# One whole block pair in every block-product feed-forward, the last norm by products with ones, and three weight sums by accumulating transfers

**Profiler page.** The page is one execution under the profiler, slowest core; times in us unless marked ns, Lnnn a source line. Parts: engine busy times, 40 slices in busy tenths (PEclk is TensorE's granted clock), DMA queues, the critical chain, the costliest instruction groups (busy, mean ns, idle before and its releaser), DMA issues.

```text
span 1770.0 us, 26240 instructions
## 1 busy us (share of the span) xinstructions
PE 1759.2 (99%) x10680; PEld 1527.0 (86%) x10680; DVE 1295.2 (73%) x1794; ACT 950.3 (54%) x1442; POOL 203.7 (12%) x223
## 2 busy tenths in 40 slices
PE   9999999999999999999999999999999999999998
PEld 7877788999999887787899999977777899999997
DVE  6878568888786765646888787689767487776765
ACT  6645444655555544755465555552567455454454
POOL 0001220110111200002011110103001101111110
PEclk9999999999999999999999999999999999999999
DMA  6221223654545342212364554443221236555442
GB/s 250 72 90 66 71 95 108 155 138 137 143 127 136 89 158 99 96 49 93 98 178 113 154 127 140 111 119 107 73 96 50 103 99 151 135 143 143 109 141 73
DMA packets 61623, 205.19 MB, mean 116 GB/s; under 512 B 7344, under 2 KB 9520, under 8 KB 53184
## 3 DMA queue, kind: packets, MB, share of 16 engines
q1 hardware_dynamic: 38832, 162.55, 27.6%
q0 software_dynamic: 17280, 31.46, 10.0%
q10 hardware_dynamic: 5392, 9.51, 1.7%
HBM read 169.38 MB, written 2.13 MB: 97 GB/s over the span
## 4 chain that ended last, share of the span: by engine, by line
PE 89%; DVE 6%; ACT 3%; issue 1%; DMA 1%; ACTq 0%; DVEq 0%; POOL 0%; SPq 0%
PE ps L1846 31%; PE ps L1497 17%; PE ps L1872 16%; PE ps L1411 6%; PE ps L1536 4%; PE ps L1659 2%; PE ps L1704 2%; PE ps L1556 2%; PE ps L1684 2%; PE ps L1895 2%; DVE WL L2531 1%; PE ps L1743 1%; PE ps L1724 1%; PE ps L1913 1%; ACT WH L1986 1%
## 5 line engine op out<-in xcount | busy, mean ns | idle before, releaser
L1846 PE MATMUL ps<-hH,WH 128*128 128x256 f32 x896 | 253.9, 283 | 0.8 <-ACT held L2063 0.8
L1846 PE MATMUL ps<-hH,WL 128*128 128x256 f32 x896 | 254.0, 283 | 0.0
L1846 PE MATMUL ps<-hL,WH 128*128 128x256 f32 x896 | 253.9, 283 | 0.0
L2553 DVE TENSOR_TENSOR WL<-raw,WH 128x1024 fp32r<-128x1024 f32 x138 | 168.2, 1220 | 113.1 <-ACT WH L1997 113.1
L2531 DVE TENSOR_TENSOR WL<-raw,WH 128x1024 fp32r<-128x1024 f32 (+1 forms) x137 | 167.5, 1260 | 89.3 <-ACT WH L1986 88.9
L1497 PE MATMUL ps<-hH,WH 128*128 128x512 f32 x528 | 208.7, 395 | 0.3 <-DVE WL L2531 0.3
L1497 PE MATMUL ps<-hH,WL 128*128 128x512 f32 x528 | 205.9, 390 | 0.0
L1497 PE MATMUL ps<-hL,WH 128*128 128x512 f32 x528 | 205.9, 390 | 0.0
L3288 POOL DMA_DIRECT2D X<-sq x120 | 104.8, 959 | 866.3 <-ACT sq L2052 864.4
L1846 PE MATMUL ps<-TH,WL 128*128 128x256 f32 x672 | 190.5, 283 | 0.0
L1846 PE MATMUL ps<-TL,WH 128*128 128x256 f32 x672 | 190.4, 283 | 0.0
(11 more groups left out here) (442 smaller groups left out, 3897.7 us busy)
## 6 DMA issues: line engine op xcount, KB each, us to landing
raw<-in_wall SPq DMA_DIRECT2D x166, 512.0 KB, 4.3
raw<-in_wall SPq DMA_DIRECT2D x65, 1024.0 KB, 4.8
X<-sq POOLq DMA_DIRECT2D x120, 256.0 KB, 4.0
bias<-in_bias ACTq DMA_DIRECT2D x12, 256.0 KB, 3.0
raw<-in_wall SPq DMA_DIRECT2D x8, 256.0 KB, 7.0
X<-in_xt SPq DMA_DIRECT2D x8, 256.0 KB, 7.8
CB<-rows ACTq DMA_DIRECT2D x8, 256.0 KB, 3.4
out_y<-X SPq DMA_DIRECT2D x8, 256.0 KB, 2.2
```

The costliest lines, as they stand in the source:

```text
L1846: mm = e.matmul(ps[b][:, 256 * u:256 * u + 256], ww[:, p, 128 * u:128 * u + 128], x, start=(opens and p == 0 and u == 0 and n == 0), stop= ...
L2553: e.tensor_tensor(L, chunk_src(c), H.bitcast(F32), ALU.subtract).then_inc(*mark("wl", "c", c))
```

**Timings so far.**

| | before |
|---|---|
| median of three runs | 1771.16 us |
| profiled execution, its own time | 1771.75 us |
| its span in the trace | 1770.0 us |
| TensorE (PE) busy | 1759.2 us, 99% |
| VectorE (DVE) busy | 1295.2 us, 73% |
| ScalarE (ACT) busy | 950.3 us, 54% |
| GpSimd (POOL) busy | 203.7 us, 12% |
| chain that ended last | PE 89%, DVE 6%, ACT 3%, issue 1%, DMA 1% |
| DVE busy, 880 to 940 us (feed-forward 1, first block steps) | 16.52, 17.58, 18.79 us of each 20 |
| DVE busy, 1420 to 1460 us (feed-forward 2, its one plain pair and first block step) | 16.60, 17.70 us of each 20 |
| sum of weight blocks on DVE (128 x 1024) | 1.22 us each |
| clock granted to TensorE | 1.00 in every slice |

**Reference program.**

```python
def conv_ffn(h, w_up, conv_w, conv_b, w_down):          # layers 0 and 1
    u, g = jnp.split(h @ w_up, 2, axis=-1)
    g = causal_dwconv(g, conv_w, conv_b)                # 3 taps along the tokens
    return (jax.nn.silu(g) * u) @ w_down

h2 = rmsnorm_2(x, norm2_g[l])                           # layer 2
g = jnp.einsum('bsd,df->bsf', h2, w_gate[l])
u = jnp.einsum('bsd,df->bsf', h2, w_up[l])
x = x + jnp.einsum('bsf,fd->bsd', jax.nn.silu(g) * u, w_down[l])
```

**Patch.**

- `WHOLE` goes from (2, 2, 1) to (1, 1, 1): in feed-forwards 0 and 1 the second plain pair becomes a block step (product list `SEQUENCE` from s = 1, as feed-forward 2 has it already).
- The norm `n2` joins `ROW_NORMS`: two products with ones and a reciprocal of the row instead of columns and spreading.
- The weight sums 5, 6 and 3 of the first block step are made by transfers from DRAM by GpSimd's queue, the second and later ones accumulating into the buffer (`wdma`, `wdma3`); sum 3 is made from all four blocks in a third buffer. In feed-forward 2 sum 3 stays on VectorE.
- The taps, silu and gate products of the plain pair of feed-forwards 0 and 1 (`wt0`, `wy0`, `wu0`) move in behind the first block products.
- A few one-time semaphores (`eps`, `KB`, `biasN`) are merged into `set`, which frees some for the new transfers.

```diff
-WHOLE = (2, 2, 1)
+WHOLE = (1, 1, 1)
...
+DMA_SUMS = {5: ("A21", "A22"), 6: ("A11", "A21", "A22"), 3: ("A11", "A21", "A22", "A12")}
+DMA_ROUNDS = (((0, 5, 0), (1, 6, 0)), ((0, 5, 1), (1, 6, 1)), ((1, 6, 2),))
+DMA_AT = {1: 0, 3: 1, 5: 2}
...
+                c["dma"] = s == WHOLE[i] and q in DMA_SUMS and (q != 3 or i < 2)
...
-                    c["place"] = {5: 0, 6: 1, 3: 0, 7: 1}[q]
+                    c["place"] = 2 if q == 3 and c["dma"] else {5: 0, 6: 1, 3: 0, 7: 1}[q]
...
-ROW_NORMS = ("ffn0", "kv", "ffn1")
+ROW_NORMS = ("ffn0", "kv", "ffn1", "n2")
...
+            if m in DMA_AT:
+                put("wdma", WINO_OF[nrm], DMA_AT[m])
...
+        if i < 2:
+            put("wdma3", i)
+        put("row_split", st)
         n = take()
...
+        put("sqrt_table", st)
         whole("g", 0, n)
...
-            put("rstd_first", st, 61)
...
-            whole("g", 1, n)
-            put("rstd_second", st)
+        put("wtS", i, 1)
+        half(1, n, 0)
+        put("row_sums", st, 61 if i == 2 else 60)
+        put("wtL", i, 1)
+        half(1, n, 1)
+        put("row_inverse", st)
...
-            for m in (0, 1):
-                put("wt0", f"g{i}", m)
-            put("wy0", i, 0)
+            if i == 2:
+                for m in (0, 1):
+                    put("wt0", f"g{i}", m)
+                put("wy0", i, 0)
...
+        elif i == 2:
+            later([("wt7", i)], [("wu0", f"u{i}", 0)], [("wu0", f"u{i}", 1)], [("wlast", i, 0)])
         else:
-            later([("wt7", i)], [("wu0", f"u{i}", 0)], [("wu0", f"u{i}", 1)], [("wlast", i, 0)])
+            later([("wt7", i)], [("wt0", f"g{i}", 0), ("wt0", f"g{i}", 1)], [("wy0", i, 0), ("wu0", f"u{i}", 0)],
+                  [("wu0", f"u{i}", 1)], [("wlast", i, 0)])
...
+                elif what == "wdma":
+                    i, r = a
+                    w.wait_ge(*at("out", OUT_OF[i], 0))
+                    for x, pn, n in DMA_ROUNDS[r]:
+                        if n:
+                            w.wait_ge(s_wsum[x] if ev.sems else None, 16 * (len(DMA_SUMS[pn]) * i + n))
+                        y = ROLE[i, DMA_SUMS[pn][n], WHOLE[i]]
+                        src = wall[:, WOFF[y]:WOFF[y + 1]]
+                        if n:
+                            e.dma_start(Wsum[x][:, :], src, accum_op=ALU.add).then_inc(s_wsum[x], 16)
+                        else:
+                            e.dma_start(Wsum[x][:, :], src).then_inc(s_wsum[x], 16)
+
+                elif what == "wdma3":
+                    i = a[0]
+                    w.wait_ge(*at("out", OUT_OF[i], 7))
+                    for n, b in enumerate(DMA_SUMS[3]):
+                        y = ROLE[i, b, WHOLE[i]]
+                        src = wall[:, WOFF[y]:WOFF[y + 1]]
+                        if n:
+                            w.wait_ge(s_wsum[2] if ev.sems else None, 16 * (4 * i + n))
+                            e.dma_start(Wsum[2][:, :], src, accum_op=ALU.add).then_inc(s_wsum[2], 16)
+                        else:
+                            e.dma_start(Wsum[2][:, :], src).then_inc(s_wsum[2], 16)
```

More of the change, by code:

```diff
@@ L178, in chunk_list @@
         for key in dict.fromkeys(SEQUENCE[i]):
-            c = {"key": (i,) + key, "i": i, "sum": None, "unit": None}
+            c = {"key": (i,) + key, "i": i, "sum": None, "unit": None, "dma": False}
             if key[0] == "q":
@@ L227, in raw_read_last @@
         for n, when, key in ([(c["unit"], at, ("wl", "c", x))] if c["unit"] is not None else
-                             [(y, at - 1.5, ("wg", "sum", x)) for y in c["sum"] if not isinstance(y, tuple)]):
+                             [(y, at - 1.5, ("wg", "sum", x)) for y in c["sum"]
+                              if not c["dma"] and not isinstance(y, tuple)]):
             out[n] = max(out.get(n, (-1, None)), (when, key), key=lambda v: v[0])
@@ L368, in conv_ahead @@
                     if CHUNKS[c]["i"] == CHUNKS[n]["i"]:
-                        if CHUNKS[c]["sum"]:
+                        if CHUNKS[c]["sum"] and not CHUNKS[c]["dma"]:
                             put("wsum", c)
@@ L605, in ffn_wino @@
         st = FFN_NORMS[i]
[L607 to L612, removed]
         def whole(name, m, n):
@@ L618, in half @@
             put("fm_half", f"g{i}", m, n, 128 * (m % 2), st, x)
-        if st in ROW_NORMS:
-            put("row_split", st)
+        if i < 2:
+            put("wdma3", i)
+        put("row_split", st)
         n = take()
-        if st in ROW_NORMS:
-            put("sqrt_table", st)
+        put("sqrt_table", st)
         whole("g", 0, n)
[L626 to L635, removed]
-            put("rstd_first", st, 61)
[L637 to L640, removed]
-            whole("g", 1, n)
-            put("rstd_second", st)
+        put("wtS", i, 1)
[4 more added lines that the diff above has]
+        put("row_inverse", st)
+        put("wtB", i, 2)
+        put("wtS", i, 2)
         done.add(n)
-        if WHOLE[i] == 1:
-            sum_ahead(i)
         put("wtL", i, 2)
@@ L1154, in program @@
         raw.append(place("raw2", [128, SLOT], offset=wino + 32768))
-        Wsum = [place(f"Wsum{x}", [128, CHUNK], offset=wino + 40960 + 4096 * x) for x in (0, 1)]
+        Wsum = [place(f"Wsum{x}", [128, CHUNK], offset=o)
+                for x, o in enumerate((wino + 40960, wino + 45056, base))]
         held_q1, held_q5, held_v = (place(f"held{x}", [128, 2, 256], offset=wino + 49152 + 2048 * x)
@@ L1189, in program @@
         s_part = [sem(f"part{i}") for i in range(2)]
+        s_wsum = [sem(f"wsum{i}") for i in range(3)]
         s_mem = [sem(f"mem{i}") for i in range(4)]
@@ L1308, in chunk_slot, with summed @@
             return [v[x // 2][:, o:o + CHUNK] for v in (WH, WL)]
+        def summed(c):
+            c = CHUNKS[c]
+            if c["dma"]:
+                x = c["place"]
+                return (s_wsum[x] if ev.sems else None), 16 * len(DMA_SUMS[c["key"][3]]) * (c["i"] + 1)
+            return at("wg", "sum", CHUNK_AT[c["key"]])
         def chunk_src(c):
@@ L1966, in scalar @@
                         e.dma_start(mrA[:, 2 * i:2 * i + 2, :], src[:, 2 * i:2 * i + 2, :]).then_inc(s_mem[i], 16)
-                    w.wait_ge(*at("eps", 1))
+                    w.wait_ge(*at("set", "eps1"))
                     e.activation(small[:, 62:63], small[:, 60:61], ACT.Copy).then_inc(*mark("wh", "warm"))
@@ L1991, in scalar @@
                     if CHUNKS[c]["sum"]:
-                        w.wait_ge(*at("wg", "sum", c))
+                        w.wait_ge(*summed(c))
                     else:
@@ L2538, in vector @@
                         if isinstance(y, tuple):
-                            w.wait_ge(*at("wg", "sum", CHUNK_AT[y]))
+                            w.wait_ge(*summed(CHUNK_AT[y]))
                             src.append(Wsum[CHUNKS[CHUNK_AT[y]]["place"]][:, :])
@@ L2867, in vector @@
                         if u["kind"] == "band":
-                            w.wait_ge(*at("biasN", 2 * u["m"] + x))
+                            w.wait_ge(*at("set", "biasN", 2 * u["m"] + x))
                         if u["kind"] == "diff":
@@ L3195, in gpsimd @@
                     e.memset(gw[:, :, :], 0.0).then_inc(*mark("set", "gw0"))
-                    e.memset(small[:, 60:61], 1e-6).then_inc(*mark("eps", 0))
-                    e.memset(small[:, 63:64], 1e-11).then_inc(*mark("eps", 2))
-                    e.memset(small[:, 61:62], 1e-5).then_inc(*mark("eps", 1))
+                    e.memset(small[:, 60:61], 1e-6).then_inc(*mark("set", "eps0"))
+                    e.memset(small[:, 63:64], 1e-11).then_inc(*mark("set", "eps2"))
+                    e.memset(small[:, 61:62], 1e-5).then_inc(*mark("set", "eps1"))
                     for n, (c, size) in enumerate(V_ONES):
@@ L3202, in gpsimd @@
                     for i, j in ((0, 0), (1, 2), (2, 3)):
-                        e.tensor_copy(KB[:, i, :], K[:, j, :]).then_inc(*mark("KB", i))
+                        e.tensor_copy(KB[:, i, :], K[:, j, :]).then_inc(*mark("set", "KB", i))
                 elif what == "fence":
@@ L3303, in gpsimd @@
                     w.wait_ge(s_bias[h % 4] if ev.sems else None, 16 * (h // 4 + 1))
-                    e.memset(bias[h % 4][0:64, 448:512], NEG).then_inc(*mark("biasN", h))
+                    e.memset(bias[h % 4][0:64, 448:512], NEG).then_inc(*mark("set", "biasN", h))
                 elif what == "rope_later":
@@ L3384, in program @@
         RCOL_USED = {"mix0": [], "kv": [("vev", "vA", 2, 2)], "n1": [("vev", "vB", 2, 2)],
-                     "n2": [("vev", "fv", 2, 1)], "last": [("spread", "n2")]}
+                     "last": [("vev", "fv", 2, 1)]}
         SQ_USED = {("ffn0", 1): [("cvD", "k", 5, 3)], ("ffn0", 2): [("cvD", "k", 4, 3)],
```

**After the run.** New time over old: 1.0138, so slower.

The changed kernel took 1795.98 us (median of four runs, 1795.53 to 1796.28) against 1771.18 us for the kernel before: 24.8 us slower, ratio 1.0138, 95% interval 1.0123 to 1.0153. The profiled execution spans 1793.5 us against 1770.0 us.

The account below looks back on a forecast made before the run. TensorE, 99% busy, was taken to set the time: 3.5 us from block steps and 1.3 us from the norm, together 4.8 us, leave 1766.4 us; 0.6 us for waits gives 1767.0 us, range 1765.4 to 1770.8 us (8 in 10).

Parts of the forecast that it names:

- The count of TensorE's work: Feed-forwards 0 and 1: block step 20.0 us replaces plain pair 21.8 us, saving 1.75 us each, 3.5 us for two.
- VectorE has room behind one plain pair: Start of block steps: VectorE, 83 to 94% busy, takes taps and gates but loses three sums of 1.22 us.
- 0.6 us for waits: Allowance for small new waits of TensorE, set against the 4.8 us gain.
- the last norm: Two products with ones at 0.227 us replace column and spreading products (0.80 and 0.81 us) on TensorE, giving 1.3 us.
- the four transfers of product 3's sum: First block step: 5 to 6 us each, 20 to 24 us together, just fitting before product 3 about 30 us after their start.
- The loss of three sums of 1.22 us: First block step: VectorE no longer makes three sums of 1.22 us, counted as relief against its added taps and gates.
- The strongest way to the other side: Transfers take 8 us each behind weight loads, ScalarE waits in order, TensorE stands 4 to 5 us in both feed-forwards: 1775 us.

**Why the prediction was wrong.**

The forecast was 1767.0 us (1765.4 to 1770.8); the kernel took 1795.98 us, 24.8 us slower than before. The main cause: behind a single plain pair (96 wide matmuls) VectorE cannot finish what the block products need (input sums, inverse of the norm row, weight conversions, taps and gates of the plain pair) in the 22 us that the pair gives it, and TensorE waits. With only the step from two plain pairs to one, and nothing else changed, the kernel took 1785.26 us, 14.2 us more; with 5.2 us of VectorE's work taken out of each of those two starts it came back to 1774.36 us. That is 10.9 us back of the 17.7 us lost: the 14.2 us, and the 3.5 us that the smaller work of TensorE should have given. The second cause is that the first weight sums are made by transfers, which cost 10.2 us.

- **The count of TensorE's work held, as far as the traces can tell.** The forecast took 21.8 us for a plain pair and 20.0 us for a block step. The distances between matmul starts at the full clock are the same after (0.227 and 0.119 us), and TensorE's busy time grew only from 1759.2 to 1760.8 us, though some of it ran at the lower clock. The 3.5 us (3.6 by the forecast's own rounded figures) were there, and were lost several times over.
- **The step that failed was that VectorE has room behind one plain pair.** The forecast named VectorE, 83 to 94% busy, as what stands against the gain, and set it aside with two reasons: it loses three weight sums, and feed-forward 2 already starts its block steps behind one pair without a wait. So it allowed 0.6 us for waits. It did not add up what differs: feed-forwards 0 and 1 have the inverse of 512 columns (3.35 us) and four taps (2.98 us) on VectorE in that stretch, feed-forward 2 had neither. The slices of the kernel before said 16.6 and 17.7 busy us of 20 for feed-forward 2 already, 5.7 us of room in 40; 6.3 us more did not fit. The waits were 13.3 us with the one pair alone, and 27.5 us over the changed kernel against 5.5 us before.
- **The same inverse spoiled the norm.** The forecast gave the last norm 1.3 us, counted on TensorE only. By itself that part made the kernel 2.9 us slower (1773.96 us, interval of the difference 1.2 to 4.6 us): the inverse went into the one stretch that had been just full, and 3.0 us of waits appeared. On columns the inverse had been of four numbers a partition.
- **The transfers were judged by their landing times, and hurt elsewhere.** The forecast feared that the four transfers of product 3's sum, one behind the other, would land late. A transfer landed in 5.6 us at the median, inside the 5 to 6 us that were estimated, and in the trace ScalarE waits for none of them. But with them the kernel is 10.2 us slower than with the sums on VectorE (1795.98 against 1785.74 us, one pair and the new norm in both). Where two pairs stand it is 3.7 us slower (1777.69 against 1773.96 us). Three things are seen. VectorE operations that fall beside GpSimd's issuing take 3.0 us where they took 1.5 and 1.95 us, ahead of each feed-forward. A small transfer of gate weights lands in 3.8 us instead of 1.8, and VectorE stands for it with the norm's sum of feed-forward 1 behind. And the sums on VectorE had filled its gaps: while ScalarE makes the high part of an input sum VectorE idles 0.91 us, in which a sum of weights of 1.22 us had run. The loss of three sums of 1.22 us was thus no gain of 3.7 us. Of the 10.2 us, 7.3 us are added waits of TensorE; how they divide among the three was not run apart, and the remaining 2.9 us were not traced.
- **A cost that the forecast did not have: the clock.** After the long waits TensorE's granted clock is 0.91 in three slices of 20 us, about 5 us of work in all by an estimate (3 x 0.09 x 20). With the one pair alone the two slices at 0.83 and 0.76 are worth some 8 us, part of which falls into the waits.

The parts do not add up singly: one pair (+14.2), norm (+2.9) and transfers (+3.7 with two pairs) make 20.8 us, and all together 24.8 us. With one pair the transfers cost more; that no slack is left there to take up what they delay is likely, and not shown. On the other side, one pair and norm together cost 14.7 us, 2.5 us less than the sum of the two. That kernel also has the taps and gates behind the first products, which was not run alone. The traces show both sides of that move: TensorE's waits for copied results in feed-forwards 0 and 1 fall from 9.1 to 5.2 us, but 4.5 us of waits of the down pieces for their operand (`FL`, made from the gates' result) appear, in this kernel and in the changed one, and in none that has the taps ahead.

The strongest way to the other side was put at 1775 us: transfers that land late, with ScalarE waiting for them in order. ScalarE's order does hold up a copy that TensorE needs, but the thing waited for is VectorE's taps and no transfer; cause and size were both missed.

What stays open: with inverse and taps cut short 5.9 us of waits for the copies of results remained. ScalarE has the silus, a table load of 1.28 us and weight conversions ahead of those copies. With the one pair alone ScalarE stood idle for 2.88 us ahead of the silus of feed-forward 0, waiting for the taps, while the copy that TensorE needed stood behind them. An order that lets the copies go first is thus an obvious rival remedy; it was not tried, and how much of the loss it would take away is not known.

**What to carry to other kernels.**

When a change trades work of the full engine for an earlier start of a stage, add up what the second engine must finish before the stage begins, and compare it with the shorter time; 73% busy on average says nothing when the slice in question is at 16 to 18 us of 20. A neighbouring stage that already works that way is evidence only after its list of operations has been laid beside the new one's. Work moved off an engine is worth what its absence frees on the path: sums that ran in gaps free little, and the queue that takes them over may hold up the first engine. And where the profile names a short copy as what ended a long wait, look at what stands ahead of it in its engine's order.

**What the runs showed of the hardware.**

**A long wait of TensorE can be paid twice.** With one plain pair alone, TensorE around its longest wait in feed-forward 0 (busy us, count, granted clock, DMA share, GB/s):

```profile
283.00:289.00 6.00, 5.62 (x47) 1.00 0.01 3
289.00:295.00 6.00, 0.36 (x4) 0.80 0.51 175
295.00:299.00 4.00, 3.78 (x17) 0.50 0.00 0
299.00:303.00 4.00, 4.00 (x34) 0.95 0.38 117
```

The granted clock falls within the wait, and after its 5.9 us it is 0.50, the lower level of 1.2 GHz, for 4 us, in which 17 matmuls of 256 columns start; in the next 4 us, at 0.95, it is 34. With the inverse moved later, where the waits are 7.4 and 9.2 us, the two slices of 20 us stand at 0.76 and 0.74. With the new norm alone, 1.6 and 1.4 us of waits close together, the slices there stay at 1.00. In the changed kernel waits of 2.1 and 1.4 us in feed-forward 2 left the clock at 1.00; with two plain pairs put back, a wait of 2.1 us at the same place, the only one in its slice, comes with 0.91:

```profile
1440.00:1460.00 20.00, 17.88 (x134) 17.55 (x134) 17.54 (x18) 15.02 (x18) 0.00 (x0) 0.91 0.28 83
```

So the length of one wait does not settle it in these runs.

**GpSimd's issuing of transfers holds VectorE up.** A VectorE operation on the input sums, with both inputs in SBUF (the on-chip memory), takes 0.48 us alone. In the changed kernel it took 3.07 us where it started while GpSimd was issuing two transfers (1425.40 to 1427.22), 0.8 us ahead of GpSimd's next addition (1426.58), and it was not done by then. The Trainium skill's page "SBUF — State Buffer", section "Who interferes with whom", says that a VectorE instruction with two inputs in SBUF contends with a GpSimd instruction that reads SBUF, over a shared pair of ports under an exclusive lock. The trace agrees in that VectorE stands: 1.51 us beside additions, 3.07 us beside additions and issues, ending 0.3 us after GpSimd both times it was read (252.31 against 252.03 us in the kernel before, 1428.83 against 1428.53 us after). The same section of the Trainium skill infers that issuing needs only the write side of the pair, so that VectorE's additions of two inputs are left alone. Here the 0.48 us operation was not done after 0.8 us beside the issuing, and a weight conversion ahead of each feed-forward took 2.9 to 3.1 us instead of 1.95; by this trace issuing does hold VectorE up. GpSimd's spans are the roughest of the profile, so the 0.8 us has some play; the 3.07 against 1.51 us, VectorE's own, has not.
